# A residual load moved into the last up round, and the snapshots' store waits split by staging buffer

## The chip, the cores and the metric

The kernel runs on one core of a Trainium2 chip. The metric is device time in microseconds (us) of one execution of the whole program. The engines of the core are named as in the profile: PE is TensorE (PEld its weight loads), ACT is ScalarE, DVE is VectorE, POOL is GpSimd, SP is SyncE, which here does nothing but issue transfers. A transfer is split over 16 DMA engines.

## What is computed

One layer of a hybrid encoder in float32, for 1024 prompt positions and 8 x 16 sample positions of width 1024. Two of its parts are feed-forward blocks (the first before, the second after the mixer), each with the hidden width 2816:

```python
def _swiglu(x, w_gate, w_up, w_down):
    return (jax.nn.silu(x @ w_gate) * (x @ w_up)) @ w_down

    xn = _modulate(_rms(x, g_ffn1), ada[:, 0], ada[:, 1])
    x = x + 0.5 * ada[:, 2][:, None] * _swiglu(xn, w_ffn1_gate, w_ffn1_up, w_ffn1_down)
    ... mixer ...
    xn = _modulate(_rms(x, g_ffn2), ada[:, 6], ada[:, 7])
    x = x + 0.5 * ada[:, 8][:, None] * _swiglu(xn, w_ffn2_gate, w_ffn2_up, w_ffn2_down)
```

The change lies in the code that both feed-forward blocks share.

## The kernel before

Each float32 operand is split into a high and a low part, and a product is three matmuls (high x high, high x low, low x high; `product`, lines 514 to 516). Large products are built from 2 x 2 blocks by a scheme with seven block products, so that sums of operand blocks, snapshots of half-finished PSUM banks and sums of results take the place of the eighth.

A feed-forward block (`ffn(f)`, f = 0 or 1, written once for each engine) has two stages. The **up stage** has `ROUNDS` = 11 rounds. Round g multiplies the normalised input, held on chip in `ops`, with 256 columns of the gate and up weights, and makes seven blocks of hidden activations. Each is split into high and low parts in one of three staging buffers (`stage_hi`, `stage_lo`, block i in buffer i % 3) and stored to HBM (`h_dram`) by `store_stage(f, g, i)`, two transfers of 256 KB each; `stage_stored[s]` counts what has landed from buffer s. ScalarE refills a buffer only when its last store has landed. The samples' activations go out through `store_samples` (`hs_stored`).

The **down stage** has `DOWN` = 8 rounds, two for each of four groups of hidden blocks. A group's seven operands are loaded back from `h_dram` into slots A to H (`load_slot`, 1,536 KB each for the first three groups) and multiplied with the down weights (`weights`, `next_weights`, 384 KB each, buffer `wraw`). The results are added to the residual `x2`, which is loaded from `x_dram` in two halves of 2,304 KB (rows 0 to 3, then 4 to 7). The memory is shared: x2 and the slots lie over `ops`, slot H, the snapshots and part of the sample operands over the staging buffers. That is why the loads wait for events of the last up round (`after(E_...)`: the named product of that round is done, so its operand may be overwritten), and why the first snapshots of the down stage wait for stores.

A round's products carry names: E_P1, E_K0 (samples), E_P5, E_P6, E_P2, E_K1 (samples), E_P7, E_P4, E_P3, in this order, each with two tiles (`[0]`, `[1]`). In the down stage's first group they read slots A (P1), B (P5), C (P6), D (P2), E (P7), F (P4) and H (P3). Between them ScalarE takes snapshots of the two accumulating banks (`snap_down`): `snap_first` after P1, which P6 waits for; snapshot 1 after P6, which P7 waits for; snapshot 2 after P7, which P4 waits for. VectorE adds snapshots and banks to x2 (line 2185), sums weight blocks (line 633) and makes the low parts of the weight units (line 606); ScalarE makes their high parts (line 600). The next round's first product waits for some of VectorE's x2 updates.

Order is fixed by hand: each engine works through its instructions in the order of the code and stops at each wait. SyncE's list at the hand-over is in `ffn` from line 754 on; its transfers go through one queue. In block one, GpSimd also loads pieces of the modulation weights (`ada_raw`, line 1054) by its own queue during the up rounds, 256 KB each, which ScalarE (line 1218) and VectorE split.

Of the kernel before, what the change touches and what calls it, by code (L numbers as in the profile page):

```python
# [14 lines left out]
KH = KT // 2  # L15
# [14 lines left out]
ROUNDS = NF // 2  # L30
# [33 lines left out]
E_P1, E_K0, E_P5, E_P6, E_P2, E_K1, E_P7, E_P4, E_P3 = ((i, i + 1) for i in range(1, 19, 2))  # L64
# [95 lines left out]
def build(nc, ins, outs):  # L160
# [3 lines left out]
    def at(name, shape, dtype=F32, offset=None):  # L164
        size = 4 * int(np.prod(shape[1:]))
        if offset is None:
            offset = cursor[0]
            cursor[0] += -(-size // 32) * 32
        assert offset + size <= nc.sbuf_usable_end, name
        return nc.alloc_sbuf_tensor_at(name, shape, dtype, offset=offset, align_bytes=32)  # L170
# [65 lines left out]
    x2 = at("x2", [P, KT, TOK], offset=base)  # L236
# [88 lines left out]
    x_dram = nc.dram_tensor("x_dram", [P, KT, TOK], F32).ap()  # L325
# [6 lines left out]
    def sem(name):  # L332
        return nc.alloc_semaphore(name)
# [8 lines left out]
    x2_loaded = [sem(f"x2_loaded{i}") for i in range(2)]  # L342
    stage_stored = [sem(f"stage_stored{i}") for i in range(3)]
    hs_stored = sem("hs_stored")
# [179 lines left out]
    def done(f, g, event):  # L524
        if isinstance(g, int) and g == ALL - 1:
            event = LAST_EVENTS[f][event]
        elif isinstance(g, int) and g == 0:
            event = FIRST_EVENTS[event]
        return g * EVENTS + (f * ALL * EVENTS + event)
# [4 lines left out]
    def summed(f, g, i):  # L534

        return g * 8 + (f * ALL * 8 + i)
# [12 lines left out]
    def depth(g):  # L549

        if not isinstance(g, int) or g < ROUNDS:
            return KH
        return GROUPS[(g - ROUNDS) // 2][1]
# [13 lines left out]
    def unit(ring, f, g, u, n):  # L567
        return ring[:, place_of(f, g, u), 0:n * P].rearrange("p (k c) -> p k c", k=n)
# [4 lines left out]
    def unit_source(u, n):  # L573

        for name, pair in (("A11", A11), ("A21", A21), ("S1", S1), ("S2", S2), ("A12", A12), ("A22", A22),
                           ("S3", S3), ("S4", S4)):
            if u in pair:
                m = pair.index(u)
                return {"A11": raw_tile(m, 0, 0, n), "A21": raw_tile(m, 0, 1, n), "S1": s1[:, m, 0:n, :],
                        "S2": raw_tile(m, 0, 0, n), "A12": raw_tile(m, 1, 0, n), "A22": raw_tile(m, 1, 1, n),  # L580
                        "S3": raw_tile(m, 0, 1, n), "S4": raw_tile(m, 1, 0, n)}[name]

    def unit_hi(act, f, g, u):

        n = depth(g)
        m = next(pair.index(u) for pair in (A11, A21, S1, S2, A12, A22, S3, S4) if u in pair)
        if u in A11 or u in A21:
            act.wait_ge(wraw_loaded[2 * m], g * 16 + (f * ALL + 1) * 16)
        elif u in A12 or u in A22:
            act.wait_ge(wraw_loaded[2 * m + 1], g * 16 + (f * ALL + 1) * 16)  # L590
        else:
            which = {S1: (1, 2), S3: (3, 5), S2: (4, 6), S4: (7, 8)}
            act.wait_ge(u_sum, summed(f, g, next(c[m] for pair, c in which.items() if u in pair)))
        if u >= S3[0] and f == 0 and isinstance(g, int) and g == ALL - 1:
            act.wait_ge(ffn_mm, done(f, g, (E_P6 if u < S4[0] else E_P7)[u % 2]))
        elif u >= WRING:
            act.wait_ge(ffn_mm, done(f, g, FREED[u - WRING]))
        elif not isinstance(g, int) or g > 0:
            act.wait_ge(ffn_mm, done(f, g - 1, FREED[u + WRING]))
        nc.scalar.activation(unit(u_hi, f, g, u, n), unit_source(u, n), ACT.Copy).then_inc(u_hi_ready, 1)  # L600
# [56 lines left out]
    with block:  # L657

        @block.sync
        def _(sp):  # L660
# [46 lines left out]
            def store_stage(f, g, i):  # L707

                order = (O_B11, O_B22, O_B21, O_T1, O_T3, O_T2, O_T4)[i]
                s = i % 3  # L710
                sp.wait_ge(stage_lo_ready, of_round(f, g, 7, i + 1))
                dst = h_dram[ds(g * (7 * P) + order * P, P), :, :]
                sp.dma_start(dst[:, 0, :], stage_hi[s][:, :].bitcast(F32)).then_inc(stage_stored[s], 16)
                sp.dma_start(dst[:, 1, :], stage_lo[s][:, :].bitcast(F32)).then_inc(stage_stored[s], 16)
# [8 lines left out]
            def load_slot(f, group, o):  # L723

                name = SLOTS[group][o]
                q0, n = GROUPS[group]
                src = h_dram.rearrange("(q o p) a t -> o p q a t", o=7, p=P)[o][:, q0:q0 + n, :, :]
                sp.dma_start(slot[name][:, 0:n, :, :].bitcast(F32), src).then_inc(slot_loaded[name], 16)
# [8 lines left out]
            def ffn(f):  # L737
# [24 lines left out]

                def after(event, rho=-1):
                    sp.wait_ge(ffn_mm, done(f, ROUNDS + rho, event))
                after(E_P6[1])
                load_slot(f, 0, 0)
                after(E_P2[1])
                load_slot(f, 0, 1)
                store_stage(f, g, 0)
                after(E_K1[1])  # L770
                sp.wait_ge(hs_stored, 32 * (f * ROUNDS + ROUNDS - 1))
                load_samples(0)
# [11 lines left out]
                next_weights(f, g + 1, 0, 0)  # L784
                next_weights(f, g + 1, 1, 0)
                store_stage(f, g, 6)
                sp.dma_start(x2[:, 0:KH, :], x_dram[:, 0:KH, :]).then_inc(x2_loaded[0], 16)
                after(E_P3[1])
                load_slot(f, 0, 5)
                next_weights(f, g + 1, 0, 1)  # L790
# [1 line left out]
                count = f * ROUNDS + ROUNDS  # L792
# [8 lines left out]
                for group in range(len(GROUPS)):  # L801
                    for half in range(2):
                        rho = 2 * group + half
# [73 lines left out]
            sp.wait_ge(rg_stored, 16)  # L877
            ada_half(5)
            ffn(0)

            def spill2(rows, cols, stored):
# [116 lines left out]
            sp.wait_ge(x_spilled_late, 48)  # L998
            sp.dma_start(x_dram[:, 6:8, PH:TOK], x[:, 6:8, PH:TOK]).then_inc(x_spilled_late, 16)
            ffn(1)  # L1000

            sp.wait_ge(tail_ready, 2)
# [76 lines left out]
        def _(act):  # L1079
# [118 lines left out]
            def ffn(f):  # L1198
# [177 lines left out]
                def down(rho):  # L1376
# [5 lines left out]
                    def snap_down(i, m, event, count):  # L1382

                        act.wait_ge(ffn_mm, done(f, g, event))
                        if rho > 0:
                            act.wait_ge(x_written, XW_BASE[f] + XW_ROUND * (rho - 1) + count)
                        dst = snap_first[:, m, :] if i == 0 else snap[:, i, m, :]
                        nc.scalar.activation(dst, bank[XB[m]][:, :], ACT.Copy).then_inc(snapped, 1)
# [62 lines left out]
                        return  # L1451
                    unit_hi(act, f, g, 12)
                    unit_hi(act, f, g, 13)
                    if rho == 0:
                        count = f * ROUNDS + ROUNDS
                        for s in range(3):
                            act.wait_ge(stage_stored[s], 32 * count * (3 if s == 0 else 2))
                        act.wait_ge(hs_stored, 32 * count)
                    snap_down(1, 0, E_P6[0], 12)
                    unit_hi(act, f, g, 14)  # L1460
                    snap_down(1, 1, E_P6[1], 14)
# [4 lines left out]
                        sample_copy()  # L1466
                    unit_hi(act, f, g + 1, 0)
                    unit_hi(act, f, g + 1, 1)
                    snap_down(2, 0, E_P7[0], 7)
                    unit_hi(act, f, g + 1, 4)  # L1470
                    snap_down(2, 1, E_P7[1], 8)
# [10 lines left out]
                for rho in range(DOWN):  # L1482
                    down(rho)
# [1932 lines left out]
```

## Time and profile before

| | us |
|---|---|
| median of 3 runs | 2484.96 (2484.96 to 2490.06) |
| profiled execution | 2487.25 |
| its span | 2485.5 |
| PE busy in the span | 2405.7 (97%) |
| DVE busy | 1674.5 (67%) |
| ACT busy | 1053.8 (42%) |

The span is the time between the first and the last instruction of the profiled execution. TensorE is busy nearly everywhere, so what matters are the few stretches in which it is not. Times of rows below are counted from the span's start; the hand-over from the up to the down stage lies near 635 us in block one and near 2192 us in block two.

### The profile page before, as it was taken

To read this page: it belongs to the slowest core of one execution; us is meant where nothing else is said; L and a number is where in the kernel's file an instruction comes from. 1 tells how busy PE (TensorE), PEld (TensorE's weight loads), DVE (VectorE), ACT (ScalarE), POOL (GpSimd) and SP (SyncE) were. 2 spreads that over 40 slices of the span, in tenths; PEclk is the share of its full clock that TensorE was granted. 3 is DMA by queue.
4 is the path that set the end of the run, shared out by engine and by line. 5 is a ranking of instruction groups with operands and counts; after the bars stand their busy time and mean duration, and the time that the engine had idled before them with its cause. 6 is when DMAs were issued, how large, how long until landed. Compare 5 with 4: busy or idle time off the path is not lost.

```text
span 2485.5 us, 31914 instructions
## 1 busy us (share of the span) xinstructions
PE 2405.7 (97%) x11469; PEld 2029.7 (82%) x11469; DVE 1674.5 (67%) x2660; ACT 1053.8 (42%) x1825; POOL 147.5 (6%) x186
## 2 busy tenths in 40 slices
PE   7899999999899999999999999999999999989997
PEld 3577777777788877999999999997777788878886
DVE  4977767766666785656666665569677667656666
ACT  3454545444333353433443334245444444433334
POOL 3000000000000000000111110000000000000000
PEclk9899999999999999999999999999999999999998
DMA  9254554555876433312221213414545543497642
GB/s 358 72 170 153 181 175 149 165 188 195 321 266 229 136 127 105 130 54 63 63 63 55 62 38 116 159 56 134 170 145 168 174 139 121 166 355 267 228 136 79
DMA packets 245520, 381.03 MB, mean 153 GB/s; under 512 B 16657, under 2 KB 158153, under 8 KB 243990
## 3 DMA queue, kind: packets, MB, share of 16 engines
q1 hardware_dynamic: 232702, 345.15, 40.1%
q0 software_dynamic: 10240, 33.56, 4.8%
q8 instruction: 70, 1.15, 0.2%
q10 hardware_dynamic: 2456, 0.75, 0.1%
q14 instruction: 52, 0.43, 0.1%
HBM read 262.93 MB, written 116.47 MB: 153 GB/s over the span
## 4 chain that ended last, share of the span: by engine, by line
PE 81%; DVE 9%; DMA 4%; issue 3%; ACT 2%; SPq 1%; DVEq 0%; ACTq 0%
PE bank L514 23%; PE bank L515 23%; PE bank L516 23%; PE bank L2877 2%; PE bank L2880 2%; PE bank L2879 2%; DMA wraw<-in_w_ffn_down 2%; DVE u_lo L606 2%; DMA h_dram<-stage_lo 1%; PE bank L2895 1%; PE bank L2897 1%; DVE wraw L633 1%; DVE x L2185 1%; PE bank L2788 1%; DMA w_ada_sb<-in_w_ada 1%
## 5 line engine op out<-in xcount | busy, mean ns | idle before, releaser
L606 DVE TENSOR_TENSOR u_lo<-wraw,u_hi 128x512 fp32r<-128x512 f32 (+2 forms) x532 | 317.1, 617 | 277.8 <-ACT u_hi L600 274.8
L514 PE MATMUL bank<-ops,u_hi 128*128 128x512 f32 x1232 | 487.4, 396 | 3.9 <-issue 2.0
L515 PE MATMUL bank<-ops,u_hi 128*128 128x512 f32 x1232 | 484.7, 393 | 0.0
L516 PE MATMUL bank<-ops,u_lo 128*128 128x512 f32 x1232 | 483.3, 392 | 0.0
L600 ACT ACTIVATE u_hi<-wraw 128x512 fp32r<-128x512 f32 (+2 forms) x532 | 287.1, 567 | 249.5 <-PE bank L516 152.9
L514 PE MATMUL bank<-xn_hi,w_hi 128*128 128x384 f32 x1104 | 370.7, 336 | 5.2 <-ACT ww L1640 2.0
L515 PE MATMUL bank<-xn_lo,w_hi 128*128 128x384 f32 x1104 | 369.5, 335 | 0.0
L516 PE MATMUL bank<-xn_hi,w_lo 128*128 128x384 f32 x1104 | 369.4, 335 | 0.0
L514 PEld LDWEIGHTS bank<-ops,u_hi 128*128 128x128 f32 x1232 | 233.8, 190 | 67.1 <-issue 5.9
L516 PEld LDWEIGHTS bank<-ops,u_lo 128*128 128x128 f32 x1232 | 233.7, 190 | 50.4
L515 PEld LDWEIGHTS bank<-ops,u_hi 128*128 128x128 f32 x1232 | 233.8, 190 | 49.0
L514 PEld LDWEIGHTS bank<-xn_hi,w_hi 128*128 128x128 f32 x1104 | 207.7, 188 | 8.5 <-ACT ww L1640 4.6
L515 PEld LDWEIGHTS bank<-xn_lo,w_hi 128*128 128x128 f32 x1104 | 207.8, 188 | 0.0
L516 PEld LDWEIGHTS bank<-xn_hi,w_lo 128*128 128x128 f32 x1104 | 207.8, 188 | 0.0
L499 DVE TENSOR_TENSOR w_lo<-raw,w_hi 128x1024 fp32r<-128x1024 f32 x62 | 77.1, 1248 | 125.5 <-ACT w_hi L494 125.5
L2185 DVE SCALAR_TENSOR_TENSOR x<-bank,ada,x 128x512 f32<-128x512 f32 x128 | 92.4, 745 | 24.9 <-PE bank L516 18.8
L1054 POOL DMA_DIRECT2D ada_raw<-in_w_ada x96 | 52.0, 541 | 777.3 <-PE bank L2897 522.2
L1985 DVE TENSOR_TENSOR ada_lo<-ada_raw,ada_hi 128x512 fp32r<-128x512 f32 x128 | 87.7, 685 | 9.2 <-ACT ada_hi L1218 9.2
L1211 ACT ACTIVATE stage_hi<-g 128x512 fp32r<-128x512 f32 x88 | 54.4, 633 | 93.0 <-DVE g L2012 53.9
L633 DVE TENSOR_TENSOR wraw<-wraw 128x512 f32<-128x512 f32 (+2 forms) x152 | 90.4, 615 | 1.1
L1211 ACT ACTIVATE stage_hi<-h 128x512 fp32r<-128x512 f32 x66 | 41.1, 626 | 110.7 <-DVE h L1978 110.7
L494 ACT ACTIVATE w_hi<-raw 128x1024 fp32r<-128x1024 f32 x62 | 65.2, 1057 | 49.6 <-DMA raw<-rg_dram 30.0
(325 smaller groups left out, 4243.3 us busy)
## 6 DMA issues: line engine op xcount, KB each, us to landing
h_dram<-stage_hi SPq DMA_DIRECT2D x154, 256.0 KB, 2.5
h_dram<-stage_lo SPq DMA_DIRECT2D x154, 256.0 KB, 2.8
ada_raw<-in_w_ada POOLq DMA_DIRECT2D x96, 256.0 KB, 3.2
raw<-in_w_in SPq DMA_DIRECT2D x48, 512.0 KB, 4.7
wraw<-in_w_ffn_gate SPq DMA_DIRECT2D x44, 512.0 KB, 4.0
wraw<-in_w_ffn_up SPq DMA_DIRECT2D x44, 512.0 KB, 4.8
wraw<-in_w_ffn_down SPq DMA_DIRECT2D x48, 384.0 KB, 5.3
x<-x_dram SPq DMA_DIRECT2D x6, 2304.0 KB, 11.9
```

Of the source, the lines that this page charges most:

```text
L494: nc.scalar.activation(w_hi[:, slot_, :], raw[:, par, :], ACT.Copy).then_inc(w_hi_ready, 1)
L499: nc.vector.tensor_tensor(w_lo[:, slot_, :], raw[:, par, :], w_hi[:, slot_, :].bitcast(F32), ALU.subtract).then_inc(w_lo_ready, 1)
L514: nc.tensor.matmul(out, hi, mov_hi, start=first, stop=False, skip_group_check=True)
L515: nc.tensor.matmul(out, hi, mov_lo, start=False, stop=False, skip_group_check=True)
L516: return nc.tensor.matmul(out, lo, mov_hi, start=False, stop=last, skip_group_check=True)
L600: nc.scalar.activation(unit(u_hi, f, g, u, n), unit_source(u, n), ACT.Copy).then_inc(u_hi_ready, 1)
L606: nc.vector.tensor_tensor(unit(u_lo, f, g, u, n), unit_source(u, n), unit(u_hi, f, g, u, n).bitcast(F32), ALU.subtract).then_inc(u_lo_read ...
L633: nc.vector.tensor_tensor(out, a, b, op).then_inc(u_sum, 1)
L1054: pool.dma_start(ada_raw[n % 2][:, :], w[k * P:(k + 1) * P, col:col + HALF])\
L1211: nc.scalar.activation(stage_hi[i % 3][:, :], src[:, :], ACT.Copy).then_inc(stage_hi_ready, 1)
L1985: nc.vector.tensor_tensor(ada_lo[n % 2][:, :], ada_raw[n % 2][:, :], ada_hi[n % 2][:, :].bitcast(F32), ALU.subtract)\
L2185: nc.vector.scalar_tensor_tensor(dst, src, prompt_scalar(v_gate, tile), dst, ALU.mult, ALU.add)\
```

## The change

The load of x2's first half stands among SyncE's instructions of the last up round: it was issued after the stores of all seven stages and the first half of the next down weights; now it is issued ahead of the loads of slots A and B, with a wait for the second tile of product P5 of the last up round, the last to read the operand blocks that it overwrites. Both blocks do this.

On ScalarE, snapshot 1 of the down stage's first round used to wait until all stores of all three staging buffers and of the samples had landed. Now it waits for staging buffer 2 alone; the waits for buffers 0 and 1 and for the samples stand ahead of snapshot 2. Nothing is added to or taken from the arithmetic or the transfers.

```diff
                 def after(event, rho=-1):
                     sp.wait_ge(ffn_mm, done(f, ROUNDS + rho, event))
+
+                after(E_P5[1])
+                sp.dma_start(x2[:, 0:KH, :], x_dram[:, 0:KH, :]).then_inc(x2_loaded[0], 16)
                 after(E_P6[1])
                 load_slot(f, 0, 0)
                 after(E_P2[1])
@@
                 store_stage(f, g, 6)
-                sp.dma_start(x2[:, 0:KH, :], x_dram[:, 0:KH, :]).then_inc(x2_loaded[0], 16)
                 after(E_P3[1])
                 load_slot(f, 0, 5)
@@
+                    count = f * ROUNDS + ROUNDS
                     if rho == 0:
-                        count = f * ROUNDS + ROUNDS
-                        for s in range(3):
-                            act.wait_ge(stage_stored[s], 32 * count * (3 if s == 0 else 2))
-                        act.wait_ge(hs_stored, 32 * count)
+
+                        act.wait_ge(stage_stored[2], 32 * count * 2)
                     snap_down(1, 0, E_P6[0], 12)
@@
                     unit_hi(act, f, g + 1, 0)
                     unit_hi(act, f, g + 1, 1)
+                    if rho == 0:
+                        act.wait_ge(stage_stored[0], 32 * count * 3)
+                        act.wait_ge(stage_stored[1], 32 * count * 2)
+                        act.wait_ge(hs_stored, 32 * count)
                     snap_down(2, 0, E_P7[0], 7)
```

On SyncE, in the last up round of block one, behind the four weight loads of the first down round (`x_98` is x2; `+` is the changed kernel):

```order
 L714 DMA h_dram<-stage_lo_85 128x512
 L694 DMA wraw<-in_w_ffn_down 128x3x256 x4
+L767 DMA x_98<-x_dram 128x4608
 L728 DMA slotA<-h_dram 128x3x1024
 L728 DMA slotB<-h_dram 128x3x1024
```

The load of x2's first half now stands ahead of slots A and B, and so ahead of everything that follows them in SyncE's queue.

On SyncE, behind the store of stage 6, where the first down round's products on slots A to E are running:

```order
 L713 DMA h_dram<-stage_hi_82 128x512
 L714 DMA h_dram<-stage_lo_85 128x512
-L787 DMA x_98<-x_dram 128x4608
 L728 DMA slotF<-h_dram 128x3x1024
 L694 DMA wraw<-in_w_ffn_down 128x3x256 x2
 L728 DMA slotH<-h_dram 128x3x1024
```

Slot F's load, the second half of the next down weights and slot H's load come directly behind stage 6's store.

On ScalarE, in the first down round of block one, from the weight units of product P3 on (`snap` are snapshots 1 and 2, each for two banks; the waits are in brackets). Before:

```order
L600 ACTIVATE u_hi<-wraw 128x384 [waits ffn_mm,u_sum] x2
L1388 ACTIVATE snap<-bank 128x512 [waits hs_stored,stage_stored2,ffn_mm,stage_stored1,stage_stored0]
L600 ACTIVATE u_hi<-wraw 128x384 [waits ffn_mm,u_sum]
L1388 ACTIVATE snap<-bank 128x512 [waits ffn_mm]
L600 ACTIVATE u_hi<-wraw 128x384 [waits ffn_mm,u_sum]
L600 ACTIVATE u_hi<-wraw 128x384 [waits ffn_mm,wraw_loaded0] x2
L1388 ACTIVATE snap<-bank 128x512 [waits ffn_mm]
```

And in the changed kernel, at the same place:

```order
L600 ACTIVATE u_hi<-wraw 128x384 [waits ffn_mm,u_sum] x2
L1390 ACTIVATE snap<-bank 128x512 [waits ffn_mm,stage_stored2]
L600 ACTIVATE u_hi<-wraw 128x384 [waits ffn_mm,u_sum]
L1390 ACTIVATE snap<-bank 128x512 [waits ffn_mm]
L600 ACTIVATE u_hi<-wraw 128x384 [waits ffn_mm,u_sum]
L600 ACTIVATE u_hi<-wraw 128x384 [waits ffn_mm,wraw_loaded0] x2
L1390 ACTIVATE snap<-bank 128x512 [waits hs_stored,ffn_mm,stage_stored1,stage_stored0]
```

The order of ScalarE's instructions is the same; three of the four store waits moved from the first snapshot to the third.

## Rows read from the trace of the kernel before

**Rows 1.** The head of the page.
```profile
span 2485.5 us, 31914 instructions
```

**Rows 2.** Windows: stretch, length, each engine's busy time, granted clock, DMA share, GB/s.
```profile
core 0: us, PE busy (x) PEld busy (x) DVE busy (x) ACT busy (x) POOL busy (x), PEclk, DMA share, GB/s
612.00:628.00 16.00, 16.00 (x72) 12.81 (x71) 9.98 (x18) 7.28 (x15) 0.30 (x1) 1.00 1.01 378
628.00:636.00 8.00, 8.00 (x41) 6.54 (x40) 5.62 (x11) 3.68 (x7) 0.00 (x0) 1.00 0.56 174
636.00:650.00 14.00, 14.00 (x64) 11.58 (x63) 10.48 (x22) 5.84 (x13) 0.00 (x0) 1.00 0.94 331
650.00:680.00 30.00, 22.92 (x90) 17.49 (x89) 15.70 (x27) 6.98 (x15) 0.00 (x0) 0.94 0.95 373
2188.00:2196.00 8.00, 8.00 (x37) 6.61 (x36) 7.45 (x15) 2.87 (x7) 0.00 (x0) 1.00 0.60 199
2210.00:2240.00 30.00, 23.27 (x90) 17.82 (x89) 16.50 (x28) 8.43 (x17) 0.00 (x0) 0.89 0.91 360
```

**Rows 3.** Timeline of TensorE: start, duration, instruction, idle before and its releaser.
```profile
622.93 0.40 PE L514 MATMUL bank<-ops,u_hi 128*128 128x512 f32 x1
...
645.42 0.39 PE L514 MATMUL bank<-slotC,u_hi 128*128 128x512 f32 x1
...
657.27 0.47 PE L514 MATMUL bank<-slotE,u_hi 128*128 128x512 f32 x1 [1.49 <-issue]
...
666.10 0.51 PE L514 MATMUL bank<-slotF,u_hi 128*128 128x512 f32 x1 [4.51 <-DMA slotF<-h_dram]
...
677.64 0.50 PE L514 MATMUL bank<-slotA,u_hi 128*128 128x512 f32 x1 [0.98 <-DVE x L2185]
...
2202.62 0.39 PE L514 MATMUL bank<-slotC,u_hi 128*128 128x512 f32 x1
...
2216.60 0.77 PE L514 MATMUL bank<-slotE,u_hi 128*128 128x512 f32 x1 [3.18 <-issue]
...
2225.26 0.50 PE L514 MATMUL bank<-slotF,u_hi 128*128 128x512 f32 x1 [2.51 <-DMA slotF<-h_dram]
...
2236.80 0.50 PE L514 MATMUL bank<-slotA,u_hi 128*128 128x512 f32 x1 [0.96 <-DVE x L2185]
```

**Rows 4.** Chain of waits, both hand-overs: start, duration, what it consists of.
```profile
634.97 7.38 DMA h_dram<-stage_lo
...
650.14 6.41 DMA h_dram<-stage_lo
...
659.10 9.20 DMA wraw<-in_w_ffn_down
...
2208.49 7.39 DMA h_dram<-stage_lo
...
2218.43 9.04 DMA wraw<-in_w_ffn_down
```

**Rows 5.** Timeline of VectorE: the first update of x2 in block one.
```profile
662.08 1.41 DVE L2185 SCALAR_TENSOR_TENSOR x<-bank,ada,x 128x512 f32<-128x512 f32 x2 [3.01 <-DMA x<-x_dram]
```

**Rows 6.** Timeline of SyncE's issues in block one (`x` is x2).
```profile
609.82 0.49 SPq L728 DMA_DIRECT2D slotA<-h_dram  x1
...
622.66 0.37 SPq L728 DMA_DIRECT2D slotC<-h_dram  x1
...
650.62 0.43 SPq L787 DMA_DIRECT2D x<-x_dram  x1
```

**Rows 7.** Timeline of ScalarE, three places in block one, one in block two.
```profile
619.49 0.63 ACT L1218 ACTIVATE ada_hi<-ada_raw 128x512 fp32r<-128x512 f32 x1 [1.49 <-DMA ada_raw<-in_w_ada]
...
642.97 1.07 ACT L1388 ACTIVATE snap_first<-bank 128x512 f32<-128x512 f32 x2
...
656.57 0.60 ACT L1388 ACTIVATE snap<-bank 128x512 f32<-128x512 f32 x1 [9.54 <-DMA h_dram<-stage_lo]
...
2201.31 1.07 ACT L1388 ACTIVATE snap_first<-bank 128x512 f32<-128x512 f32 x2
```

**Rows 8.** DMA packets from 656.6 to 659 us, where x2's first half was being moved.
```profile
DMA packets 54, 1.00 MB, mean 415 GB/s; under 512 B 0, under 2 KB 0, under 8 KB 0
```

## The prediction

> **What bounds the kernel now.** I read the page for the span [rows 1], then the stretches around the two places where the up stage hands over to the down stage, one per feed-forward block (about 650 and 2210 us): TensorE, busy without a gap before, is busy 22.92 and 23.27 us of 30 there, while the DMA engines are busy 0.95 and 0.91 of the time [rows 2]. TensorE's timeline shows the gaps: the tiles on slot E start after 1.49 and 3.18 us of idleness, those on slot F after 4.51 and 2.51 (both times released by the landing of F), the next group's slot A after 0.98 and 0.96, released by VectorE's update of x2 [rows 3]. Part of this stretch runs at half the clock: the granted clock means 0.94 and 0.89 [rows 2].
>
> The chain of waits says which of these gaps ends last [rows 4]. In block one it runs: stage 2's low half, issued at 634.97 and landed 7.38 us later, which ScalarE needs to copy stage 5; then stage 6's low half, stored from 650.14 to 656.55, with a snapshot and a weight split behind it; then the down weights' second half, issued at 659.10 and landed at 668.30; and from there VectorE's work up to the tile on slot A at 677.64. Block two has the same chain; of its transfers the last two are shown. The queue explains the landing: stage 6's store, x2's first half (landed by 662.06, when VectorE starts on it [rows 5]), slot F (666.06, the end of TensorE's idleness less a few hundredths), weights (668.30). Each lands one service time behind its forerunner, though x2 and F were issued within a microsecond of the store. So the issue times do not matter there; what stands in SyncE's queue ahead does. x2's first half takes 662.06 - 656.55 = 5.5 us of it.
>
> **The change, part by part.**
>
> *Taken out of the late queue.* The 2,304 KB of x2's first half no longer stand ahead of slot F, the weights and slot H: 5.5 us earlier for all three, in each block.
>
> *Put in early.* Its new place is behind the four weight loads and ahead of slot A, which was issued at 609.82 [rows 6]; both events that slot A waits for, and the one x2 now waits for, are past by then, so SyncE is held up only by one issue, about 0.5 us. The event it needs, product P5, comes before P6, for which slot A waits, so no later wait moves. Transfers already fill the engines from 612 to 628 (share 1.01), so A, B, the samples, C and stages 0 and 1 each land up to 5.5 us later. Cover: slot C is issued at 622.66 and first used at 645.42, 22.8 us later; A and B have more. I cost this at nothing.
>
> *What of the 5.5 us is left by the time it matters.* From 628 to 636 the engines are busy only 0.56 of the time, against 1.01 when full: 8 x 0.45 = 3.6 us are free. In block two, from 2188 to 2196, 0.60: 8 x 0.41 = 3.3 us [rows 2]. Work that is queued already can use these. This leaves a backlog of 1.9 and 2.2 us behind slot D. No row shows how a queued slot D would run; its bounds are that it drains no more (1.9, 2.2) and that the slightly under-full stretch that follows takes another microsecond (0.9, 1.2). I take the middle, 1.4 and 1.7 us. It delays stage 2's store by as much, hence the copy of stage 5 that waits for it, the first snapshots behind it on ScalarE, stage 5's store, and slot E's issue behind that on SyncE. TensorE waits for the first snapshot only from 645.42 and 2202.62; ScalarE made both in 1.07 us from 642.97 and from 2201.31 [rows 7], so 1.4 us just fit in block one, and 1.7 us stall TensorE by about a microsecond in block two, where it has to wait for slot E or F a little later anyway. Cost nothing.
>
> *The waits of the snapshots.* The snapshot at 656.57 had sat 9.54 us behind stage 6's store [rows 7]. Now only stage 5's store, issued ahead of slot E's load, holds it, and it comes before TensorE asks for it: the tiles on slot E start at 655.8 (657.27 - 1.49). That moves TensorE into the wait for F: E's tiles took 666.10 - 4.51 - 657.27 = 4.3 us, so they end at 660.1, while F lands at 666.06 - 5.5 + 1.4 = 662.0. Also the weights' second half is issued some 6 us sooner, but it stands behind F in the queue and lands one service after it: 668.30 - 4.1 = 664.2. So this part gains nothing by itself; F hides it. The three other waits now stand ahead of the third snapshot; behind them on ScalarE are the unit conversions of the next round. Stage 6's store lands at about 658.0, the product that the third snapshot needs ends half way through E's tiles, at about 658, and TensorE asks for it only with F, at 662.0: nothing.
>
> *Where the end moves.* In block one VectorE's chain of 9.3 us (668.30 to 677.64) starts at 664.2, so slot A starts at 673.5. TensorE gets there itself by 662.0 + 10.6 = 672.6, taking the time from F to A of before less its 0.98 of idleness, half clock included. VectorE stays last. Gain 5.5 - 1.4 = 4.1 us. In block two likewise: weights at 2218.43 + 9.04 - 3.8 = 2223.7, slot A at 2233.0 instead of 2236.80; gain 5.5 - 1.7 = 3.8 us. Behind slot A TensorE runs almost without gaps, and the next loads are released by its own events, so the lead is kept.
>
> *Sum.* 4.1 + 3.8 = 7.9 us off the profiled execution's 2487.25 us (span 2485.5 [rows 1]) is 2479.3. The median of the runs, 2484.96, lies 2.3 us lower; from there it is 2477, my number. The gain is thus the idle transfer time that the early place finds, not x2's transfer time. Ends for the sum: 0 (all 5.5 us of backlog live on) to 11.0 us (none does).
>
> **The rivals.**
> 1. *Hidden anyway.* Triggers slip along with the backlog (stage 2's store, stage 5's copy, slot E), so that all 5.5 us survive to F. For: exactly these waits stand on the chain [rows 4]. Against: the free 3.6 and 3.3 us. Gain 0 to 2 us: 2484.
> 2. *More.* Slot D, queued behind other work, runs faster than now, and no backlog is left: 11.0 us, 2474. For: from 636 to 650 the share is 0.94, not 1.01 [rows 2]. Against: the 3.6 and 3.3 us free are less than 5.5.
> 3. *GpSimd's weight piece is held up in block one.* A piece of the modulation weights, loaded by another queue, lands just at 619.47, with ScalarE sitting 1.49 us for it [rows 7], while slot A is moved. x2 moves in packets of 18 KB (1.00 MB in 54 [rows 8]). If the piece came only with slot A's new end, about 625 (619.5 + 5.5), ScalarE would give TensorE the last snapshot of the round a good microsecond later, past 626, instead of before 622.93 [rows 3]: over 3 us of stall, with the clock at half behind it as after the gaps of 2.5 and 4.5 us, some 5 us in all. Block one would then gain nothing, block two, which has no such pieces, its 3.8: 2481. The Trainium skill (DMA: Bandwidth & Descriptors, section Queues, rings and completion order) says that an engine takes turns between queues packet by packet, which makes large packets ahead worse for a small transfer. The rows give no such measurement; I leave it 1 in 10.
> 4. *Slower.* Stage 2's store, held by a backlog of more than 5.5 us, keeps stage 5's copy and with it the first snapshots on ScalarE, and slot E's issue: from 5.5 us on each further microsecond is lost outright in both blocks. It needs x2 to take 8.5 us instead of 5.5, in an early place with nothing drained; then 3 us per block, 6 in all: 2491. Against: served in a full queue it took 5.5 us.
> 5. *It does not move.* SyncE reaches the load only behind the weight loads, but that is still 41 us before its old place at 650.62 [rows 6]; 2485.
>
> **How the numbers follow.** Chances: forecast 0.58 (own range 2474.5 to 2480), hidden 0.14, more 0.10, weight piece 0.10, slower 0.06, not moved 0.02. A measurement of this kernel can tell about 0.2%, 5 us, from no change. Faster by more than that: most of the forecast (0.54), all of "more", a little of the weight piece: 0.67. Slower: 0.06. The rest, 0.27, is within 0.2%. From 2473 to 2485.5 lie forecast, "more", weight piece and nearly all of "hidden".
>
> **What the changed kernel's profile would show.** x2's first load issued near 610 and 2170; the share from 628 to 636 near 1; stage 2's store 1 to 2 us later; the snapshot's 9.54 us wait down to 1 or 2; the gap before E gone, the one before F 2 to 3 us; weights landing 4 us sooner, at 664 and 2223.7, and slot A's tile at 673.5 and 2233.0, still released by VectorE. I am wrong if F's landing does not move, if a gap opens before 623 or at slot C beyond a microsecond, or if another wait holds slot A.

## The result, and the profile after

| | before | after |
|---|---|---|
| median | 2484.98 us (8 runs) | 2476.19 us (8 runs) |
| ratio, 95% interval | | 0.9960 [0.9949, 0.9970] |
| profiled execution, its span | 2487.25, 2485.5 | 2480.76, 2479.0 |
| hand-over, block one | 42.42 us | 39.18 us |
| hand-over, block two | 44.37 us | 40.60 us |

The change makes the kernel 0.4% faster. **Hand-over** stands here and below for the time from the down stage's first tile on slot A to the next round's first tile on slot A, both read from TensorE's timeline (635.22 to 677.64 us in block one before [rows 3]). The prediction and the expectations call the later tile the next group's; it belongs to the second round of the same group, for slot A's next load is issued only at 682.02 us in block one before. One of e5's ten runs below took 3989.26 us, in a slow state with a mean granted clock of 0.555, and is left out. The two hand-overs shrank by 3.24 and 3.77 us, 7.0 together, in the profiled executions, whose spans differ by 6.5. Absolute times of the two profiles can't be subtracted: this one is already 2.5 us ahead when slot A begins in block one, before anything in the hand-over could matter. So places are compared by their distance from slot A's first tile. Before, these tiles stand at ([rows 3] has the later ones):

```profile
635.22 0.39 PE L514 MATMUL bank<-slotA,u_hi 128*128 128x512 f32 x1
...
2192.42 0.39 PE L514 MATMUL bank<-slotA,u_hi 128*128 128x512 f32 x1
```

The head of the changed kernel's page (to [rows 1]):

```profile
span 2479.0 us, 31916 instructions
```

Its windows, with the columns of [rows 2] and its stretches at the same distance from slot A's first tile (2.47 us earlier in block one, 6.81 in block two):

```profile
core 0: us, PE busy (x) PEld busy (x) DVE busy (x) ACT busy (x) POOL busy (x), PEclk, DMA share, GB/s
609.53:625.53 16.00, 16.00 (x72) 12.82 (x71) 9.89 (x18) 7.07 (x15) 0.30 (x1) 1.00 1.00 392
625.53:633.53 8.00, 8.00 (x41) 6.54 (x40) 5.62 (x11) 3.69 (x7) 0.00 (x0) 1.00 1.04 401
633.53:647.53 14.00, 13.92 (x62) 11.22 (x61) 9.38 (x20) 6.62 (x15) 0.00 (x0) 1.00 0.88 303
647.53:677.53 30.00, 26.28 (x107) 20.50 (x106) 18.75 (x33) 7.50 (x15) 0.00 (x0) 0.94 0.83 320
2181.19:2189.19 8.00, 8.00 (x37) 6.61 (x36) 7.45 (x15) 2.88 (x7) 0.00 (x0) 1.00 1.05 408
2203.19:2233.19 30.00, 25.36 (x112) 19.76 (x111) 16.86 (x29) 7.77 (x16) 0.00 (x0) 1.00 0.81 311
```

The stretches that were half empty (628 to 636 and 2188 to 2196 before) are full now (1.04 and 1.05, against 0.56 and 0.60), and the late stretches, which were full, have room (0.83 and 0.81, against 0.95 and 0.91). TensorE works 26.28 and 25.36 us of 30 there instead of 22.92 and 23.27.

TensorE's timeline, the places of [rows 3]:

```profile
632.75 0.39 PE L514 MATMUL bank<-slotA,u_hi 128*128 128x512 f32 x1
...
653.51 0.39 PE L514 MATMUL bank<-slotE,u_hi 128*128 128x512 f32 x1
...
660.43 0.50 PE L514 MATMUL bank<-slotF,u_hi 128*128 128x512 f32 x1 [2.68 <-DMA slotF<-h_dram]
...
671.93 0.50 PE L514 MATMUL bank<-slotA,u_hi 128*128 128x512 f32 x1 [1.00 <-DVE x L2190]
...
2185.61 0.39 PE L514 MATMUL bank<-slotA,u_hi 128*128 128x512 f32 x1
...
2196.95 0.47 PE L514 MATMUL bank<-slotC,u_hi 128*128 128x512 f32 x1 [0.99 <-issue]
...
2207.63 0.48 PE L514 MATMUL bank<-slotE,u_hi 128*128 128x512 f32 x1
...
2214.69 0.50 PE L514 MATMUL bank<-slotF,u_hi 128*128 128x512 f32 x1 [2.27 <-DMA slotF<-h_dram]
...
2226.21 0.51 PE L514 MATMUL bank<-slotA,u_hi 128*128 128x512 f32 x1 [0.98 <-DVE x L2190]
```

The gaps ahead of E are gone; the gaps ahead of F are 2.68 and 2.27 us and still end with F's landing; slot A is still released by VectorE. A new gap of 0.99 us stands ahead of slot C in block two, where E's tiles follow without one.

The chain of waits at both hand-overs (to [rows 4]; the transfers of it):

```profile
632.49 9.40 DMA h_dram<-stage_lo
...
652.00 10.58 DMA wraw<-in_w_ffn_down
...
2186.67 8.99 DMA h_dram<-stage_lo
...
2205.65 11.23 DMA wraw<-in_w_ffn_down
```

Stage 2's store, the first link, takes longer: it lands 9.14 us after slot A's first tile instead of 7.13 in block one, 10.05 instead of 8.27 in block two. That is the backlog the early load leaves: 2.0 and 1.8 us. Stage 6's store is no longer a link. The weights' second half is still the last transfer, and it lands 29.84 and 31.27 us after slot A's first tile instead of 33.08 and 35.05. The first link of block two before, which [rows 4] leaves out:

```profile
2193.34 7.35 DMA h_dram<-stage_lo
```

Issues of SyncE (to [rows 6]) and ScalarE's timeline (to [rows 7]), both in block one:

```profile
607.36 0.49 SPq L767 DMA_DIRECT2D x<-x_dram  x1
...
650.16 0.43 SPq L728 DMA_DIRECT2D slotF<-h_dram  x1
650.63 2.03 SPq L694 DMA_DIRECT2D wraw<-in_w_ffn_down  x2
```

```profile
618.48 0.63 ACT L1220 ACTIVATE ada_hi<-ada_raw 128x512 fp32r<-128x512 f32 x1 [2.94 <-DMA ada_raw<-in_w_ada]
...
646.75 0.60 ACT L1390 ACTIVATE snap<-bank 128x512 f32<-128x512 f32 x1 [0.18 <-DMA h_dram<-stage_lo]
```

The snapshot that had sat 9.54 us now waits 0.18. Two of ScalarE's weight units stand just behind it; SyncE may refill `wraw` only when VectorE has made those units' low parts, so the weights' second half is now issued directly behind F (650.63 and 652.00), where it had been issued 7 and 8 us after F before (658.20 and 659.10 against 651.09).

### The profile page after: what moved, and what is told of

Its sections match the earlier page's. It is cut to its first block, busy times and chain, and to the rows that moved or that the text cites. A ratio compares the mean times of both kernels' runs of the same rounds, so it can differ in the third digit from the quotient of the medians.

```text
span 2479.0 us, 31916 instructions
## 1 busy us (share of the span) xinstructions
PE 2401.6 (97%) x11469; PEld 2026.7 (82%) x11469; DVE 1673.2 (67%) x2660; ACT 1053.3 (42%) x1825; POOL 147.8 (6%) x186
## 4 chain that ended last, share of the span: by engine, by line
PE 79%; DVE 10%; DMA 4%; issue 3%; ACT 2%; SPq 1%; DVEq 0%; ACTq 0%
PE bank L514 23%; PE bank L515 22%; PE bank L516 22%; DMA wraw<-in_w_ffn_down 2%; PE bank L2882 2%; PE bank L2884 2%; PE bank L2885 2%; DVE u_lo L606 2%; DVE wraw L633 1%; PE bank L2900 1%; DMA h_dram<-stage_lo 1%; PE bank L2902 1%; DVE x L2190 1%; PE bank L2793 1%; DMA w_ada_sb<-in_w_ada 1%
```

## Experiments

The theory on record: x2's first half takes 5.5 us of the late queue; what its early place can't fill with idle transfer time comes back as backlog; the rest is the gain; the snapshot waits by themselves are worth nothing. The rival that matters most for the code: the snapshot waits are what brings the gain. All results in one table; "weights" is the landing of the weights' second half after slot A's first tile. Each ratio is to runs of the kernel before taken beside that kernel, with medians of 2482.9 to 2485.78 us, so medians of different rows can't be subtracted. The last two columns are read from one profiled execution of each kernel.

| kernel | median, us | ratio to before [95%] | hand-overs, us | weights, us |
|---|---|---|---|---|
| before | 2482.9 to 2485.78 | | 42.42 / 44.37 | 33.08 / 35.05 |
| changed | 2476.19 | 0.9960 [0.9949, 0.9970] | 39.18 / 40.60 | 29.84 / 31.27 |
| changed, again | 2477.62 | 0.9963 [0.9950, 0.9975] | 38.86 / 40.80 | 29.52 / 31.46 |
| e1 waits only | 2484.11 | 1.0005 [0.9995, 1.0014] | 42.65 / 44.59 | 33.31 / 35.26 |
| e2 load only | 2480.09 | 0.9986 [0.9977, 0.9995] | 42.88 / 41.21 | 33.54 / 31.66 |
| e5 load only, again | 2480.53 | 0.9972 [0.9962, 0.9982] | 41.89 / 42.52 | 30.61 / 33.18 |
| e6 load, units first | 2476.18 | 0.9966 [0.9955, 0.9977] | 38.81 / 40.88 | 29.47 / 31.54 |
| e3 load ahead of weights | 2473.48 | 0.9962 [0.9947, 0.9977] | 37.47 / 39.49 | 28.13 / 30.16 |
| e3, again | 2474.87 | 0.9966 [0.9953, 0.9979] | 37.25 / 39.23 | 27.92 / 29.90 |
| e4 load ahead of slot D | 2485.17 | 1.0008 [0.9998, 1.0018] | 42.73 / 44.40 | 33.39 / 35.06 |
| e7 weights ahead of F | 2476.50 | 0.9963 [0.9950, 0.9976] | 37.83 / 40.51 | 23.89 / 26.05 |
| e8 F behind E | 2475.95 | 0.9968 [0.9956, 0.9980] | 37.17 / 39.15 | 27.84 / 29.82 |
| e9 E ahead of stage 5 | 2471.10 | 0.9950 [0.9938, 0.9962] | 37.71 / 37.06 | 28.38 / 27.73 |
| e10 E early, F late | 2472.37 | 0.9950 [0.9936, 0.9964] | 37.12 / 38.01 | 27.79 / 28.68 |

What lies outside the two hand-overs takes 2393.8 to 2400.3 us in these profiles, in no order that follows the edits, so the hand-overs carry the effect and medians a few microseconds of spread besides.

**The halves of the change.** e1 keeps the new waits and puts the load back:

```diff
-                after(E_P5[1])
-                sp.dma_start(x2[:, 0:KH, :], x_dram[:, 0:KH, :]).then_inc(x2_loaded[0], 16)
@@
                 store_stage(f, g, 6)
+                sp.dma_start(x2[:, 0:KH, :], x_dram[:, 0:KH, :]).then_inc(x2_loaded[0], 16)
```

> The kernel before with the snapshot waits of the changed one, x2's first half still loaded late. The hand-over is measured from the first tile on slot A to the first tile on the next group's slot A: 42.42 us (block one) and 44.38 us (block two) before, 39.18 and 40.60 in the changed kernel. Theory 'the queue decides': the slot E tiles start 1.5 and 3.2 us earlier, the gap before slot F grows by as much, F and the weights land as before: 42.4 and 44.4, time as before (2485, within 2 us). Rival 'the waits carry part of the gain': slot A 2 us or more sooner in each block, 2481 or less.

No gain. TensorE's timeline of e1 in block one shows that the idle time merely moved into the wait for F:

```profile
652.45 0.39 PE L514 MATMUL bank<-slotE,u_hi 128*128 128x512 f32 x1
...
663.16 0.80 PE L514 MATMUL bank<-slotF,u_hi 128*128 128x512 f32 x1 [6.46 <-DMA slotF<-h_dram]
```

1.49 + 4.51 = 6.0 us of idleness ahead of E and F before [rows 3], 6.46 now ahead of F alone.

e2 keeps the load and puts the old waits back (three stores' buffers and the samples, all ahead of snapshot 1):

```diff
-                        act.wait_ge(stage_stored[2], 32 * count * 2)
+                        for s in range(3):
+                            act.wait_ge(stage_stored[s], 32 * count * (3 if s == 0 else 2))
+                        act.wait_ge(hs_stored, 32 * count)
```

> The changed kernel with the snapshot waits of before: only the load is moved. Theory 'the queue decides': the slot E tiles wait for stage 6's store again, about 3.5 us with the clock at half behind it, but the weights still land about 29.8 and 31.3 us behind slot A's first tile and VectorE's chain starts there: 39.2 to 40 and 40.6 to 41.5 us, 2476 to 2478. Rival 'both parts are needed': stage 6's store stays the last wait and half of the gain is lost, 41 and 42.5 us, 2480 or more.

By the prediction this should have done nearly what the whole change does. It did so in block two (41.21) and not at all in block one (42.88). SyncE's issues of e2 there, and ScalarE's snapshot:

```profile
649.87 0.43 SPq L728 DMA_DIRECT2D slotF<-h_dram  x1
657.80 1.94 SPq L694 DMA_DIRECT2D wraw<-in_w_ffn_down  x2
```

```profile
656.17 0.60 ACT L1390 ACTIVATE snap<-bank 128x512 f32<-128x512 f32 x1 [10.03 <-DMA h_dram<-stage_lo]
```

The snapshot waits 10.03 us for stage 6's store, and with it the units behind it and the weights' issue: 8 us after F's, as before the change. What is different is the queue. The transfers from 655 to 668 us, in 40 slices (busy share in tenths, GB/s, and their total), in e2:

```profile
DMA  9999996545012669764575577799999999998999
GB/s 416 403 403 429 403 441 265 214 189 176 38 41 88 164 214 347 262 183 170 154 136 126 173 192 217 299 384 318 388 391 391 378 403 429 403 643 340 529 466 441
DMA packets 1504, 3.92 MB, mean 301 GB/s; under 512 B 62, under 2 KB 830, under 8 KB 1477
```

and in the changed kernel:

```profile
DMA  9999999999999999999999999997987939292959
...
DMA packets 1626, 5.46 MB, mean 420 GB/s; under 512 B 67, under 2 KB 835, under 8 KB 1523
```

In e2 the queue runs dry before the weights arrive in it: 38 to 88 GB/s in three slices from 658.25 us on. The kernel before issued the weights just as long after F, and its queue was full (404 GB/s in the 13 us at the same distance from slot A's first tile), because x2's first half, still in the queue ahead of F, was being moved.

e5 is e2 once more, and e6 lets e2's weights go: ScalarE makes its two units ahead of the old waits (their old places keep them in the later rounds alone), so that the snapshots still wait for stage 6's store.

> The load moved, the old snapshot waits, once more. If the late issue of the weights' second half onto a queue that is running dry costs block one its gain: again 41 to 43 us in block one and about 41.2 in block two. If the first run's 42.9 us in block one was an accident of its transfers: 39.5 to 40 there.

```diff
                     if rho == 0:
+                        unit_hi(act, f, g, 14)
+                        unit_hi(act, f, g, 15)
                         count = f * ROUNDS + ROUNDS
                         for s in range(3):
                             act.wait_ge(stage_stored[s], 32 * count * (3 if s == 0 else 2))
```

> The load moved and the old snapshot waits, but ScalarE makes the first down round's last two weight units ahead of the store waits, so that the weight buffers come free and SyncE can issue the weights' second half some 6 us sooner, while the snapshots still wait for stage 6's store. Late weights are what costs block one: 39.3 to 40 us in block one, 40.6 to 41.2 in block two, 2476 to 2477 us. Late tiles on slot E, held by the snapshot, are what costs it: as with the load alone, 42 to 43 and 41.2 us, 2480 us.

e5: 41.89 in block one, within what was expected of late weights, but set by another transfer: its weights land at 30.61, from which VectorE would give 39.9. Slot H's load, which stands behind the weights on SyncE, was held up with them, and TensorE waits for it; the tile on slot A follows without a wait:

```profile
668.04 0.50 PE L514 MATMUL bank<-slotH,u_hi 128*128 128x512 f32 x1 [2.34 <-DMA slotH<-h_dram]
...
673.88 0.39 PE L514 MATMUL bank<-slotA,u_hi 128*128 128x512 f32 x1
```

H lands at 36.01 there, against 33.66 and 33.35 in the changed kernel's two profiles. In block two e5 takes 42.52, 1.3 more than e2, and there the weights do set it: they land 1.7 to 1.9 us later than in the changed kernel (33.18 against 31.46 and 31.27). So the late issue into a dry queue costs 2.7 to 4.0 us in block one (41.89 and 42.88 against 38.86 and 39.18) and 0.4 to 1.9 in block two. e6: 38.81 and 40.88, the changed kernel's time, although TensorE reaches E as late as in e5 (23.49 and 26.24 us after slot A's first tile against 23.88 and 26.09):

```profile
655.73 0.76 PE L514 MATMUL bank<-slotE,u_hi 128*128 128x512 f32 x1 [2.91 <-issue]
...
671.06 0.50 PE L514 MATMUL bank<-slotA,u_hi 128*128 128x512 f32 x1 [1.05 <-DVE x L2191]
```

Late tiles on E cost nothing here; weights issued late, and slot H behind them, do. What the change of the waits is worth is the issue time of these loads, not the snapshots' own times. Its size is less sure than its sign: of the whole runs only e2's lie clear of the changed kernel's (0.9986 [0.9977, 0.9995]), e5's don't (0.9972 [0.9962, 0.9982]), and e5's profiled execution, at 2481.90 us, was the slowest of its nine.

**The place of the load.** e3 puts it ahead of the four weight loads of the last up round; e4 behind stage 1's store and the samples', right ahead of slot D.

```diff
+                after(E_P5[1])
+                sp.dma_start(x2[:, 0:KH, :], x_dram[:, 0:KH, :]).then_inc(x2_loaded[0], 16)
                 next_weights(f, g, 0, 0)
                 next_weights(f, g, 1, 0)
                 next_weights(f, g, 0, 1)
                 next_weights(f, g, 1, 1)
-                after(E_P5[1])
-                sp.dma_start(x2[:, 0:KH, :], x_dram[:, 0:KH, :]).then_inc(x2_loaded[0], 16)
```

> The changed kernel with x2's first half issued still earlier, ahead of the four down weight loads of the last up round, as soon as product P5 is done. Theory 'the gain is the idle transfer time that the place finds': between the weight loads there is some 2.3 us more of it in block one and over 4 in block two, so the backlog behind slot D goes from about 2 us to 0: 36.9 to 37.5 and 38.9 to 39.3 us, 2472. Rival 'the rest is bound by something else' (slot D's or E's own slowness, VectorE): 39.2 and 40.6, 2476. Rival 'the weights are late': a gap at slot A's first tiles or before, 2478 or more.

```diff
                 after(E_P4[1])
+                sp.dma_start(x2[:, 0:KH, :], x_dram[:, 0:KH, :]).then_inc(x2_loaded[0], 16)
                 load_slot(f, 0, 3)
```

> The changed kernel with x2's first half issued later, directly ahead of slot D, when the idle stretch (628 to 636 in block one of the trace of before) is nearly over. Theory 'the gain is the idle transfer time that the place finds': only 1 to 1.5 us of it are left, the backlog is 4 to 4.5 us: 41 to 41.5 and 43 to 43.5 us, 2482, with a gap of 2 us or more before slot C, since stage 2's store holds ScalarE. Rival 'any place ahead of slot E does': 39.2 and 40.6, 2476.

| place | backlog at stage 2's store, us | hand-overs shorter by, us | sum |
|---|---|---|---|
| e3 | 0.29 / 0.85 | 4.95 / 4.88 | 5.2 / 5.7 |
| e3, again | -0.05 / 0.85 | 5.17 / 5.14 | 5.1 / 6.0 |
| changed kernel | 2.01 / 1.78 | 3.24 / 3.77 | 5.3 / 5.6 |
| changed, again | 1.85 / 1.81 | 3.56 / 3.57 | 5.4 / 5.4 |
| e4 | 5.72 / 5.56 | -0.31 / -0.03 | 5.4 / 5.5 |

The backlog is the landing of stage 2's low half after slot A's first tile, less that of before (7.13 / 8.27). Gain and backlog make 5.1 to 6.0 us at every place, about x2's 5.5. e4 has nothing idle left ahead of it and gives everything back, by a wait that grew: in block one ScalarE's copy of stage 5 sits 8.96 us for stage 2's store, and TensorE, which needs the snapshot behind that copy, idles 3.78 us ahead of slot C. ScalarE's and TensorE's timelines of e4:

```profile
646.78 0.63 ACT L1212 ACTIVATE stage_hi<-g 128x512 fp32r<-128x512 f32 x1 [8.96 <-DMA h_dram<-stage_lo]
```

```profile
648.00 0.77 PE L514 MATMUL bank<-slotC,u_hi 128*128 128x512 f32 x1 [3.78 <-issue]
```

The changed kernel was also run once more beside e5 to e7:

> The changed kernel once more, beside the following runs. All theories: hand-over (first tile on slot A to the next group's first tile on slot A) 39.2 us in block one, 40.6 in block two, and about 2476 us.

38.86 and 40.80 us, ratio 0.9963: as before.

**What ends last.** In the table, hand-over less weights is 9.32 to 9.34 us in 24 of the 28 hand-overs, before and after. The others are both of e7, block one of e5 (slot H) and block two of e2 (9.55: TensorE runs without a gap from its late tiles on E to slot A). Another transfer ends near the same moment: x2's second half lands within 0.06 us of slot A's tile in 18 of the 28. It isn't what holds slot A: in e8 and e9 the tile starts 0.5 to 0.6 us ahead of that landing, and still 9.33 after the weights. e7 takes the link to the weights away: it is e3 with the weights' second half issued ahead of F.

```diff
-                load_slot(f, 0, 5)
                 next_weights(f, g + 1, 0, 1)
                 next_weights(f, g + 1, 1, 1)
+                load_slot(f, 0, 5)
```

> x2's first half loaded ahead of the weights of the first down round, and in the late queue the second half of the next weights ahead of slot F. If VectorE's chain, which starts with these weights, is what ends last at slot A: weights about 2 us sooner, F as much later, hand-over 36.3 to 36.8 us in block one and 38.3 to 38.8 in block two, 2471 to 2472 us. If F's landing ends last: 37.5 us or more in block one and 39.5 or more in block two, 2473 to 2476 us.

The weights land 4.2 and 4.1 us sooner than in e3, F 1.8 and 1.9 us later, and the hand-overs are 0.4 and 1.0 us longer. VectorE no longer ends last; TensorE goes from F to A without a wait:

```profile
661.27 0.50 PE L514 MATMUL bank<-slotF,u_hi 128*128 128x512 f32 x1 [3.14 <-DMA slotF<-h_dram]
...
671.32 0.39 PE L514 MATMUL bank<-slotA,u_hi 128*128 128x512 f32 x1
```

From F's tile to A's it is 10.05 us, in block two 10.58. So transfers race: slot A begins 9.33 us after the weights or some 10.1 to 10.6 after F, whichever is later, and in block one of e5 slot H came later than both.

**A faster version.** All three start from e3. e8 moves slot F's load directly behind slot E's:

```diff
                 load_slot(f, 0, 4)
+                after(E_P3[1])
+                load_slot(f, 0, 5)
                 next_weights(f, g + 1, 0, 0)
                 next_weights(f, g + 1, 1, 0)
                 store_stage(f, g, 6)
-                after(E_P3[1])
-                load_slot(f, 0, 5)
```

> As e3_ahead_of_weights, and slot F's load directly behind slot E's, ahead of the first half of the next down weights, for whose buffers SyncE waits 3 us. F then lands 3 to 4 us sooner and TensorE has no gap before F; stage 6's store stands behind F, but is needed only by the third snapshot. If VectorE's chain, which begins with the weights' second half (28.1 and 30.2 us from slot A in e3), is what ends last at the next slot A: 37.2 to 37.7 us in block one and 39 to 39.6 in block two, no better than e3, about 2473 us. If F's landing sets the end: 36 to 36.6 and 37.3 to 38, some 2 to 3 us faster than e3.

e9 is e8 with slot E's load ahead of stage 5's store, and e10 has this move alone, with F in its place behind stage 6's store:

```diff
+                load_slot(f, 0, 4)
                 store_stage(f, g, 5)
-                load_slot(f, 0, 4)
```

> As e8_f_behind_e, and slot E's load ahead of the store of stage 5, so that it starts some 2.6 us sooner, in a stretch in which the transfers of e3 slow down to 144 to 262 GB/s (about 642 to 645 us). If what is gained is the idle transfer time that an earlier place finds: F near 20 us from slot A, the weights' second half near 25.5, both 2 to 3 us sooner than in e3, hand-over 34.8 to 36.5 us in block one and 36.5 to 38.5 in block two, 2468 to 2471 us. If stage 5's store, now behind slot E's 1,536 KB, comes too late for the snapshot that the tiles on slot E need: a gap of 1 us or more before E, 37.5 and 39.5 us or more, 2474 us or more.

> The load ahead of the weights of the first down round, once more, beside the two others: 37.5 us in block one, 39.5 in block two, 2473.5 us.

> As e9_e_before_stage5, but slot F's load back in its place behind stage 6's store (so e3_ahead_of_weights with slot E's load alone moved, ahead of stage 5's store). If stage 6's store, waited for by the third snapshot, is what held slot F's tiles in e8 and e9 (it landed 25.7 to 27.8 us from slot A, F's tiles began 0.7 us later): it lands near 22 us, F near 25 and F's tiles begin there, with the weights' second half at 26.5 to 27.7: 36 to 36.8 us in block one, 36.9 to 37.3 in block two, 2470 to 2471 us. If the early place of slot E fills no idle time: as e3, 37.3 and 39.3 us, 2474 us.

e8 is no better than e3, as VectorE's rule has it: F lands 3.6 us sooner, the weights 0.3 sooner and hand-overs with them (37.17 / 39.15). F's tiles didn't start sooner: a new wait stands ahead of them, the third snapshot, which needs stage 6's store, now behind F: it lands 25.75 us after slot A's first tile in block one, F's first tile starts at 26.47. e9 gains 2.2 to 2.4 us on e3's two profiles in block two and nothing in block one. Why block one gains nothing stays open. In both blocks ScalarE's snapshot 1 waits for stage 5's store, which now stands behind E (5.88 and 5.20 us of wait), and the weights' issue waits with it; the two links of e9's chain in either block:

```profile
644.47 8.71 DMA h_dram<-stage_lo
...
655.73 8.18 DMA wraw<-in_w_ffn_down
...
2194.67 8.04 DMA h_dram<-stage_lo
...
2205.26 6.70 DMA wraw<-in_w_ffn_down
```

The second is issued 20.2 and 21.0 us after slot A's first tile, in e3 17.2 and 19.5: late in both blocks, so the late issue alone doesn't tell them apart. What differs is the queue: in block one the first piece of the weights' first half lands 2.58 us behind F, in block two 1.04, and the second half behind it is later by nearly as much. No run shows what held it. e10's F starts when it lands, at 661.14, 25.64 us after slot A's first tile, so the snapshot no longer holds it, which was the first half of its theory; but its weights land at 27.79 and 28.68, about 1 us later than thought, and set 37.12 and 38.01. e9 and e10 have the same ratio to before, 0.9950. Against e3 at 0.9962 and 0.9966 and the changed kernel at 0.9960 and 0.9963 their intervals overlap, but the two hand-overs together say which way it goes: 74.8 and 75.1 us against 76.5 to 77.0 in e3 and 79.7 to 79.8 in the changed kernel.

## Why the prediction came out as it did

Point by point, by its own steps. The forecast was 2477.0; the two medians of the changed kernel are 2476.19 and 2477.62. The sum under it was 7.9 us; the profiled hand-overs give 7.0 and, in the second profile, 7.1. That the medians came within a microsecond of the forecast is partly luck: what lies outside the hand-overs differs by 6.5 us between the profiles. And the number didn't put the step that failed to the test, since the change has both parts.

- **What bounds the kernel.** Right: the chain from stage 2's store to the weights' second half and VectorE's 9.3 us behind it. That 9.3 proved the firmest number of all (24 of 28). Only the name of the tile it leads to was wrong: the next round's, not the next group's.
- **Taken out of the late queue, 5.5 us.** Right: 5.1 to 6.0 in three places.
- **Put in early, at nothing.** Right. TensorE is busy for all of 609.53 to 633.53 us, and the four weight loads, A, B and the samples came in time.
- **Backlog 1.4 and 1.7 us.** In block two right (1.78), in block one mis-sized: 2.01 in the first profile, 1.85 in the second. The middle between "drains no more" (1.9) and "another microsecond" was the wrong choice there; nothing more drained. The stretch behind (636 to 650 us before, 633.53 to 647.53 now) fell from 0.94 to 0.88 busy instead of filling up, since stage 5's store and slot E were issued 2.0 us later themselves (11.4 us after slot A's first tile instead of 9.4 for E), by the triggers that rival 1 named. F then lands 27.64 instead of 30.84 us after slot A's first tile, 3.2 us sooner, where 4.1 were forecast; the hand-over shows the same (3.24).
- **Slot C.** Right: about a microsecond in block two (0.99), which the later wait for F hides.
- **The snapshot waits gain nothing by themselves, and issue times do not matter there.** This is the step that failed. By themselves is right (e1), but the conclusion that the load alone makes the gain is wrong: without the change of the waits the 7.0 us of the profiled hand-overs shrink to 2.7 (e2: -0.46 + 3.16) or 2.4 (e5: 0.53 + 1.85), and the whole runs' gain of 0.40 and 0.37% to 0.14 and 0.28%. Issue times did not matter in the trace of before because x2's load kept the queue full until the late weights came. The change takes that cover away. The prediction noted that the weights would be issued some 6 us sooner and valued it at zero, by the old queue; it should have asked what they, and slot H behind them, would cost if they stayed late in the new one.
- **Where the end moves.** Weights were forecast 29.0 and 31.3 us after slot A's first tile, slot A's next at 38.3 and 40.6; measured 29.84 and 31.27, 39.18 and 40.60. VectorE stayed last (1.00 and 0.98 us of wait), the gap ahead of E went, that ahead of F is 2.68 and 2.27 (forecast 2 to 3).
- **The lead is kept.** Right within what the profiles can say, by the spread outside the hand-overs.
- **Rivals.** Hidden anyway: refuted, though its mechanism took 0.9 us. More: not for this place; e3 comes nearest with 9.8 us of both hand-overs. The weight piece of block one: ScalarE's wait for it grew from 1.49 to 2.94 us, so it came 1.45 us later beside the 18 KB packets, and TensorE had no gap there. It landed at 618.45 us, just behind x2's half (618.26) and well ahead of slot A (622.11), so it was not held up to slot A's end. The Trainium skill (DMA: Bandwidth & Descriptors, section Queues, rings and completion order) says that an engine takes turns between queues packet by packet; a delay beside larger packets fits that, but no run here changes the packets alone. Slower: its threshold of 5.5 us is what e4 stands on (backlog 5.72 and 5.56, gain -0.31 and -0.03).

One thing that might look like a gain is none: in block two the mean granted clock of the late stretch rose from 0.89 to 1.00. Before, after the 3.18 us of idleness ahead of E, part of the stretch ran at the lower of the two levels (the first tile on E took 0.77 us [rows 3], now 0.48). TensorE's tiles got shorter by it, but slot A is set by VectorE at the end of both kernels (0.96 and 0.98 us of wait).

## What to carry to other kernels

A transfer taken out of a full queue gains its service time less what its new place can't fill with idle transfer time: measure the idle share of the stretch it moves into, and expect the rest back. The transfer that is taken out may be the cover of something else, so ask of every late issue behind it what it costs in a queue that is no longer full; of two parts of a change one can be worth nothing alone and the other much less than both together. And read which transfer starts the last link: here 9.33 us after the weights was a better forecast than any gap on TensorE.

## What was not expected of the hardware

- A transfer put onto a dry queue was much slower here than its service time behind others. The weights' two pieces of 384 KB land 1.1 us apart in the changed kernel's full queue; in e2 and e5, issued at a dry or thin one, they landed 3.70 to 6.60 us after their own issue, the second piece 1.5 to 3.6 us behind the first. In block one of e2 the second, issued at 658.70, landed 6.60 us later, with slot H's and x2's second half issued 1.2 and 1.6 us behind it, moving at the same time. Why that second piece took 6.60 us there and 4.40 in block two was not settled.
- The profiled hand-overs repeat closely where the queue is full (39.18 and 38.86; 40.60 and 40.80) and scatter by 1.0 and 1.3 us where it is thin (42.88 and 41.89; 41.21 and 42.52).
